# The last group of expert tiles in three column parts, each in its own PSUM bank

### What is the reference?

```python
def rms_norm(x, g):
    xf = x.astype(jnp.float32)
    y = xf * lax.rsqrt(jnp.mean(xf * xf, axis=-1, keepdims=True) + EPS)
    return (y * g.astype(jnp.float32)).astype(x.dtype)
...
        act = jax.nn.gelu(jnp.einsum("thkd,td->thk", u_sel, xb)) * g
        v_sel = jnp.take(v_tab, idx, axis=0)
        return jnp.einsum("thk,thkd->td", act, v_sel)
...
    return h + peer_ffn(rms_norm(h, norm_ffn_g), peer_w_q, peer_sub_keys, peer_u, peer_v)
...
    return rms_norm(h, norm_final_g)
```

### What was edited?

In the last group the 1024 columns are done in three parts: columns 0 to 511 in bank 6, 512 to 767 in bank 4, 768 to 1023 in bank 5. For these parts bank 6 goes on from the sum of the earlier groups, while banks 4 and 5 start anew. Bank 7 is therefore complete after the group before, and VectorE adds it to `h_own` ahead of the parts. VectorE then adds, squares and sums each part. GpSimd multiplies only columns 0 to 511 by the gain; VectorE's last instruction multiplies the other 512 by the reciprocal root and the gain together. ScalarE scales the first half instead of the second.

```diff
+PARTS = ((6, 0, HALF), (4, HALF, HALF + D // 4), (5, HALF + D // 4, D))
...
-    job(("values",), [6, 7], "dve", SLOTS - 1)
+    job(("values",), [4, 5, 6, 7], "dve", SLOTS - 1)
...
-            if i + 1 == PANELS:
-
+            if i + 1 < PANELS:
                 for n in range(4):
-                    last = value(n, 0)
-                last.then_inc(S["first_values"], 1)
+                    value(n, ps[:, 6, :], 0, HALF, i + n == 0, False)
+                    last = value(n, ps[:, 7, :], HALF, D, i + n == 0, i == PANELS - 2 and n == 3)
+                    last.then_inc(S["used"], 1)
+                continue
+
+            for bank, first, end in PARTS:
                 for n in range(4):
-                    value(n, 1).then_inc(S["used"], 1)
-                continue
-            for n in range(4):
-                value(n, 0)
-                value(n, 1).then_inc(S["used"], 1)
+                    last = value(n, ps[:, bank, 0:end - first], first, end, first > 0 and n == 0, n == 3)
+                    if end == D:
+                        last.then_inc(S["used"], 1)
+                if end < D:
+                    last.then_inc(S["early_values"], 1)
...
-        sc.wait_ge(S["gained"], 2)
-        fn(y_out[:, HALF:D], y_sq[:, HALF:D], ACT.Copy, scale=col(C_YSS)).then_inc(S["final_ready"], 1)
+        sc.wait_ge(S["gained"], 1)
+        fn(y_out[:, 0:HALF], y_sq[:, 0:HALF], ACT.Copy, scale=col(C_YSS + len(PARTS) - 1)).then_inc(S["final_ready"], 1)
...
-        for n in range(2):
-            cols = slice(n * HALF, (n + 1) * HALF)
-            pool.wait_ge(S["y_ready"], n + 1)
-            tt(y_sq[:, cols], h_own[:, cols], gain_out[:, cols], ALU.mult).then_inc(S["gained"], 1)
+        pool.wait_ge(S["y_ready"], 1)
+        tt(y_sq[:, 0:HALF], h_own[:, 0:HALF], gain_out[:, 0:HALF], ALU.mult).then_inc(S["gained"], 1)
...
+        v.wait_ge(S["used"], 2 * S_V + 4 * (PANELS - 1))
+        link(dv.tensor_tensor(h_own[:, HALF:D], ps[:, 7, :], h_own[:, HALF:D], ALU.add))
+        for n, (bank, first, end) in enumerate(PARTS):
+            if end < D:
+                v.wait_ge(S["early_values"], n + 1)
+            else:
+                wait_job(v, "values")
+            cols = slice(first, end)
+            dv.tensor_tensor(h_own[:, cols], ps[:, bank, 0:end - first], h_own[:, cols], ALU.add).then_inc(S["y_ready"], 1)
+            v.wait_ge(S["y_ready"], n + 1)
+            so_far = col(C_YSS + n - 1) if n else 0.0
+            link(dv.tensor_tensor_reduce(y_out[:, cols], h_own[:, cols], h_own[:, cols], 1.0, so_far, ALU.mult, ALU.add,
+                                         col(C_YSS + n)))
+        var = col(C_YSS + len(PARTS) - 1)
+        inverse(var, var, D, "yvar_ready")
+        v.wait_ge(S["gain_in"], 16)
         v.wait_ge(S["yrstd_ready"], 1)
-        v.wait_ge(S["gained"], 1)
-        dv.tensor_scalar(y_out[:, 0:HALF], y_sq[:, 0:HALF], col(C_YSS), None, ALU.mult).then_inc(S["final_ready"], 1)
+        dv.scalar_tensor_tensor(y_out[:, HALF:D], h_own[:, HALF:D], var, gain_out[:, HALF:D], ALU.mult,
+                                ALU.mult).then_inc(S["final_ready"], 1)
```

More of the change, by code:

```diff
@@ L288, in build @@
         weight_exp=1, sel_ready=1, same_ready=1, hot_ready=1, weighed_ready=1,
-        first_values=1, root_loaded=1, y_ready=1, gained=1, yvar_ready=1, yrstd_ready=1, final_ready=1)
+        early_values=1, root_loaded=1, y_ready=1, gained=1, yvar_ready=1, yrstd_ready=1, final_ready=1)
     S = {}
@@ L736, in _, with value @@
             pe.wait_ge(S["weighed_ready"], i + 1)
-            def value(n, k):
+            def value(n, to, first, end, start, stop):
                 a = 4 * i + n
                 rows = slot_ready(S_V + a // 2)[:, a % 2 * D:(a % 2 + 1) * D]
-                return mm(ps[:, 6 + k, :], hid[:, a, :], rows[:, k * HALF:(k + 1) * HALF], start=a == 0, stop=a == TILES - 1)
-            if i + 1 == PANELS:
+                return mm(to, hid[:, a, :], rows[:, first:end], start=start, stop=stop)
+            if i + 1 < PANELS:
                 for n in range(4):
-                    last = value(n, 0)
-                last.then_inc(S["first_values"], 1)
-                for n in range(4):
-                    value(n, 1).then_inc(S["used"], 1)
-                continue
-            for n in range(4):
-                value(n, 0)
-                value(n, 1).then_inc(S["used"], 1)
+                    value(n, ps[:, 6, :], 0, HALF, i + n == 0, False)
[3 more added lines that the diff above has]
+            for bank, first, end in PARTS:
+                for n in range(4):
+                    last = value(n, ps[:, bank, 0:end - first], first, end, first > 0 and n == 0, n == 3)
[3 more added lines that the diff above has]
+                    last.then_inc(S["early_values"], 1)
     @block.scalar
@@ L960, in _ @@
                                 ps[:, 5 + i % 3, :].rearrange("p (t a) -> p t a", a=P), ACT.Copy, scale=1.0 / W_SCALE), "g", i)
-        fn(col(C_YSS + 2), ones[:, 0:1], ACT.Sqrt).then_inc(S["root_loaded"], 1)
-        root("yvar_ready", 1, "yrstd_ready", col(C_YSS))
+        fn(col(C_YSS + 3), ones[:, 0:1], ACT.Sqrt).then_inc(S["root_loaded"], 1)
+        root("yvar_ready", 1, "yrstd_ready", col(C_YSS + len(PARTS) - 1))
         sc.wait_ge(S["yrstd_ready"], 1)
-        sc.wait_ge(S["gained"], 2)
-        fn(y_out[:, HALF:D], y_sq[:, HALF:D], ACT.Copy, scale=col(C_YSS)).then_inc(S["final_ready"], 1)
+        sc.wait_ge(S["gained"], 1)
+        fn(y_out[:, 0:HALF], y_sq[:, 0:HALF], ACT.Copy, scale=col(C_YSS + len(PARTS) - 1)).then_inc(S["final_ready"], 1)
     @block.gpsimd
```

### What did one profiled run look like?

The page is one execution under the profiler, slowest core; times in us unless marked ns, Lnnn a source line. Parts: engine busy times, 40 slices in busy tenths (PEclk is TensorE's granted clock), DMA queues, the critical chain, the costliest instruction groups (busy, mean ns, idle before and its releaser), DMA issues.

```text
span 754.6 us, 9349 instructions; the slowest of 8 cores (753.4 to 754.6 us)
## 1 busy us (share of the span) xinstructions
PE 735.3 (97%) x3938; PEld 519.5 (69%) x3938; DVE 274.6 (36%) x727; ACT 150.7 (20%) x250; POOL 25.6 (3%) x24
## 2 busy tenths in 40 slices
PE   4999999999999999999999999999999999999996
PEld 4986674666564459999999999999444444444442
DVE  2794994322001159940025665665600000000002
ACT  2215534426200231000202322322000000000000
POOL 2222200000000000000000000000000000000001
PEclk9999999999999999999999999999999999999999
DMA  8998998000479997899997777777999999999950
GB/s 247 320 330 246 317 332 305 0 1 0 168 168 350 270 311 262 275 294 288 293 305 259 261 264 255 264 264 255 300 299 319 298 306 304 313 291 317 307 196 28
DMA packets 28616, 192.07 MB, mean 255 GB/s; under 512 B 3328, under 2 KB 3584, under 8 KB 6816
## 3 DMA queue, kind: packets, MB, share of 16 engines
q1 hardware_dynamic: 28576, 191.49, 79.2%
HBM read 190.95 MB, written 0.52 MB: 254 GB/s over the span
## 4 chain that ended last, share of the span: by engine, by line
PE 87%; DMA 6%; DVE 3%; SPq 1%; ACT 1%; issue 1%; DVEq 0%
PE ps L705 30%; PE ps L741 29%; PE ps L437 10%; DMA xtok<-xtok 5%; PE ps L601 4%; PE ps L561 4%; PE ps L730 2%; PE ps L562 2%; DVE conv L1064 2%; SPq L348 1%; PE ps L494 1%; DMA ring<-wfront 1%; PE ps L452 1%; PE ps L585 1%; PE ps L660 1%; PE ps L476 1%
## 5 line engine op out<-in xcount | busy, mean ns | idle before, releaser
L705 PE MATMUL ps<-xsT,ring 128*128 128x128 f32 x2048 | 232.8, 275 | 0.0
L705 PEld LDWEIGHTS ps<-xsT,ring 128*128 128x128 f32 x2048 | 230.3, 192 | 0.0
L741 PE MATMUL ps<-ring,hid 128*128 128x512 f32 x512 | 219.9, 592 | 0.0
L741 PEld LDWEIGHTS ps<-ring,hid 128*128 128x128 f32 x512 | 97.2, 190 | 122.0 <-issue 122.0
L1331 DVE TENSOR_TENSOR h_own<-ps,h_own 128x512 f32<-128x512 f32 x1 | 0.7, 692 | 202.6 <-PE ps L741 202.6
L1064 DVE SCALAR_TENSOR_TENSOR conv<-u,vec,conv 128x128 f32<-128x128 f32 x240 | 65.4, 354 | 0.0
L944 ACT ACTIVATE hid<-ps 128x512 f32<-128x512 f32 x32 | 19.1, 597 | 190.5 <-PE ps L705 190.5
L476 PE MATMUL ps<-xgain,ring 128*128 128x158 f32 x256 | 36.9, 308 | 11.0 <-DMA ring<-wfront 11.0
L762 ACT ACTIVATE stat<-stat 128x1 f32<-128x1 f32 (+2 forms) x6 | 1.2, 204 | 222.9 <-DVE stat L1028 222.9
L1296 DVE TENSOR_TENSOR same<-iota,selT 128x512 f16<-128x512 f16 x32 | 22.0, 689 | 64.8 <-PE ps L730 46.6
L476 PEld LDWEIGHTS ps<-xgain,ring 128*128 128x128 f32 x256 | 36.5, 198 | 11.0 <-DMA ring<-wfront 11.0
(11 more groups left out here) (187 smaller groups left out, 514.2 us busy)
## 6 DMA issues: line engine op xcount, KB each, us to landing
ring<-utab SPq DMA_DIRECT2D x64, 1024.0 KB, 6.7
ring<-vtab SPq DMA_DIRECT2D x64, 1024.0 KB, 7.1
ring<-wfront SPq DMA_DIRECT2D x35, 1024.0 KB, 12.3
xall<-xall SPq DMA_DIRECT2D x8, 512.0 KB, 26.0
xtok<-xtok SPq DMA_DIRECT2D x8, 512.0 KB, 8.7
wkv<-wkv SPq DMA_DIRECT2D x1, 1280.0 KB, 21.5
ring<-wfront SPq DMA_DIRECT2D x2, 512.0 KB, 9.2
wq<-wq SPq DMA_DIRECT2D x1, 1024.0 KB, 29.2
```

The costliest lines, as they stand in the source:

```text
L705: last = mm(ps[:, bank, k * P:(k + 1) * P], w[:, c, k * P:(k + 1) * P], xsT[:, 4 * half + c, :], start=half == 0 and k == 0 and c == 0, st ...
L741: return mm(ps[:, 6 + k, :], hid[:, a, :], rows[:, k * HALF:(k + 1) * HALF], start=a == 0, stop=a == TILES - 1)
```

### What were the times without the change?

| | before |
|---|---|
| time, median of 3 runs | 756.5 us (755.85 to 756.55) |
| the profiled execution's own time | 756.23 us |
| its span on the slowest core (core 1) | 754.6 us |
| spans of the 8 cores | 753.4 to 754.6 us |
| TensorE busy | 735.3 us (97%) |
| VectorE busy | 274.6 us (36%) |
| last VectorE scaling of a half (start, duration) | 750.68, 0.49 us |
| last ScalarE scaling of a half (start, duration) | 750.68, 0.72 us |
| issue of the transfer that stores `y_out` | 751.42 us |

### What did the forecast say?

The prediction took the chain after TensorE's last matmul to count in full, VectorE's earlier work being hidden. Its terms, -1.16 - 0.27 - 0.27 + 0.1 = -1.6 us, gave 754.9 us, range 754.1 to 756.1.

### Faster or slower?

The edit hardly moved the run time (-0.18%).

The changed kernel took 755.18 us (median of 15 runs) against 756.55 us for the kernel before on the same chip. The ratio is 0.9982 with a 95% interval of 0.9973 to 0.999: 0.18% less, or 1.4 us (0.8 to 2.0). The ratio leaves out runs in which the cores of a die ran at a lower granted clock; the two medians include them.

A forecast was written before the change was run, and what follows sets the result against it.

The forecast's parts named there:

- One engine waits for the other: Last square-and-sum, after the last matmul: waits for GpSimd's second multiplication; without that multiplication it loses 1.16 us.
- two cases: Last pair: VectorE 1.85 us, GpSimd starting 0.04 us later takes 1.26; first pair: VectorE 0.11 us ahead, 0.69 against 1.70.
- The starting value as the rival: The 1.85 us comes from the starting value in `stat`; both small parts pay 1.16 us, about 756.3 us; no separate chance.
- Narrower parts: After the last matmul, 256 columns take 0.42 instead of 0.69 us: 0.27 saved in add, 0.27 in square-and-sum.
- 0.1 us more on TensorE: Last group's matmuls: sixteen 256-column instructions replace eight of 512, 3.54 for 3.44 us, 0.1 us added.
- The end costs nothing: Final scaling: ScalarE's 0.72 us still decides, as VectorE's combined scaling should take 0.69 us.
- The second part's work stays hidden: Before the third part: GpSimd may delay the second part's add to about 746.5, still a microsecond before the third is ready.
- the sum of 1.6 us: Whole change: -1.16 - 0.27 - 0.27 + 0.1 = -1.6 us, giving 754.9 us, 0.21% less.
- the bound of 0.2%: Whole time: limit for counting as faster; over 0.2% faster had 0.50, within 0.2% 0.46, slower 0.04.

### Why was the prediction right, and where it was off?

The main cause of the outcome is a clash that the change removes. In the kernel before, GpSimd's second multiplication started with VectorE's last square-and-sum, and that one took 1.85 us; with only the multiplication taken off GpSimd it took 0.75 us, 1.10 us less. Nothing hid this time, as it lay in the chain behind TensorE's last matmul. The second cause is that only 256 columns are left after that matmul instead of 512: the three parts alone, with GpSimd's second multiplication kept, shortened the chain by 0.53 us. The multiplication taken away alone shortened it by 1.00 us, the 1.10 less 0.10 for a longer scaling at the end. Together they are the 1.53 us that the whole change takes from the stretch between the last add and the store (3.99 to 2.46 us). The whole time fell by 0.18% (0.10% to 0.27%), about 1.4 us. How it splits is read from these stretches alone: the whole times of the two single changes, with ratios of 0.9972 to 1.0 and 0.9981 to 1.0003, do not tell them from the kernel before.

The steps of the prediction, one by one:

- **One engine waits for the other, worth 1.16 us.** Right in kind and nearly in size: 1.10 us measured. The missing 0.06 us is the reading of the starting value from `stat`, which remains (0.75 against 0.69 us).
- **Which engine waits.** The prediction set two cases side by side and left open what decides between them: VectorE lost where it started 0.04 us ahead of GpSimd, and won with 0.11 us. The order does decide: with GpSimd's second multiplication started 0.24 us later, VectorE was 0.28 us ahead and kept its 0.75 us, and GpSimd took 1.59 instead of 1.26. But the order is not that of the starts in the trace. With the starting value taken away the lead was still 0.04 us and VectorE won, at 0.69 us. So the operation without a starting value won with 0.04 and 0.11 us, and the one with a starting value lost with 0.04 and won with 0.28. It would fit that the operation reads its starting value first, which costs 0.06 us, more than the lead of 0.04; no run measured that moment itself.
- **The starting value as the rival.** As a cost of its own it fell: 0.06 us. As the reason why GpSimd came first it stood: it is all that differs between the 1.85 us and the 0.69 us at an equal lead. It gains nothing to remove it, since the addition of one column that then joins the two sums took 1.09 us behind GpSimd: 3.96 us from the last add to the store, against 3.99.
- **Narrower parts, 0.27 us in the add and 0.27 in the square-and-sum.** Right: 0.69 to 0.42 and 0.75 to 0.48 us.
- **0.1 us more on TensorE.** Not seen, and the sign was wrong. From the release of the add of bank 6 to the release of the last add it was 743.93 to 747.43 = 3.50 us with eight instructions of 512 columns, and 744.85 to 748.30 = 3.45 us with sixteen of 256, or 0.216 us each. In the changed kernel itself the eight instructions of 512 columns before them took 3.50 us too (741.35 to 744.85, from the add of bank 7 to that of bank 6). The prediction's prices, 0.221 us for 256 columns and 0.430 for 512, were busy times over counts, the first from another stage of the kernel. The split cost nothing here.
- **The end costs nothing.** Mis-sized by 0.1 us: from the start of the root to the store it took 750.44 to 751.42 = 0.98 us before and 749.67 to 750.76 = 1.09 us after. VectorE's combined scaling took 0.75 us instead of the estimated 0.69 and began 0.07 us after ScalarE's.
- **The second part's work stays hidden.** Right: its add and its square-and-sum were done, and VectorE waited 0.62 us for TensorE, before the third. But GpSimd's remaining multiplication did not delay the add, which the prediction had thought possible: VectorE waited 0.30 us for TensorE, and the add began 0.81 us before GpSimd's end, and took its 0.42 us. What GpSimd slowed was the square-and-sum behind it, by 0.16 us.

Three small misses nearly cancel (the clash 0.06 us smaller, TensorE 0.15 us better, the end 0.11 worse), so the sum of 1.6 us was met by 1.58 us in the trace. That it was met so closely is partly luck. The measured 1.4 us, or 0.18%, is smaller, but its interval of 0.8 to 2.0 us holds both, and the bound of 0.2% too; whether the true gain is above or below 0.2% stays open.

Of these clashes the Trainium skill says, in "SBUF — State Buffer", section "SBUF: two separate sides", that VectorE and GpSimd have a pair of ports in common, "an exclusive lock, not a bandwidth split", which VectorE wants for an operation with two SBUF inputs or in a two-port mode, and that the one that starts first keeps it for the whole instruction. The traces agree in the main: the wide and the narrow square-and-sum both lost 1.10 us, VectorE kept its 0.75 us when GpSimd was held back, and in the changed kernel VectorE's add of the second part, with one input in PSUM, kept its 0.42 us beside GpSimd's multiplication. They differ on "starts first" where that is read as the start in the trace: with a starting value VectorE started 0.04 us ahead and lost. And VectorE's wait ended 0.20 us before the recorded end of GpSimd's instruction, not at it.

### What carries over to other kernels?

In a chain that everything waits for, look at what GpSimd does beside each VectorE operation with two SBUF inputs, however narrow, or with a wide single one. An operation that is 1.1 us longer than its twin elsewhere in the same trace is a better hint than any idle time, since the wait is counted as busy. Take the GpSimd operation out of that moment. A short delay or a lighter VectorE operation can hand the wait on: with GpSimd's second multiplication started 0.24 us later the end was 0.56 us shorter and not 1.10, since ScalarE then waited 0.58 us for GpSimd's result. What is left after the last matmul should be narrow; the split cost nothing here on TensorE.

### What did the runs show of the hardware?

- An addition of a single column on VectorE, with two inputs in SBUF, took 1.09 us. It began while GpSimd's multiplication of 512 columns ran, and ended within 0.02 us of it. Being narrow did not protect it.
- With one input the width mattered. VectorE's scaling of 512 columns with one tensor input in SBUF took 0.74 us where it began during GpSimd's multiplication, and 0.49 us without it. A scaling and a reciprocal of one column, wholly beside such a multiplication, took their usual 0.15 and 0.16 us. An add of 256 columns with its other input in PSUM was not slowed either (0.42 us).
- Where VectorE waited, its wait ended 0.20 us before GpSimd's recorded end, in each of four cases. Counted back from its end by the time that it takes alone, the last square-and-sum of the kernel before began its work at 748.16 + 1.85 - 0.75 = 749.26 us, and GpSimd ended at 749.46. In the changed kernel the second part's square-and-sum gives 747.03 + 0.64 - 0.48 = 747.19 against 747.39. The third part's with GpSimd's second multiplication kept (776.30 against 776.50) and the scaling of 0.74 us (777.37 against 777.57) give the same. With this 0.20 us the price of the clash follows from the two starts and GpSimd's duration: 748.20 + 1.26 - 0.20 - 748.16 = 1.10 us. Whether GpSimd's recorded end is late or it lets VectorE go before its end, no run here settles.
